# Attention: the turned probabilities in two pieces of 512 and 768 columns where there were three, the scores still in three matmul groups

## The edit

The list of pieces has two entries for a latent query block, key blocks 0 to 3 (512 columns) and 4 to 9 (768 columns), in place of three. The copies to pth, the subtractions to ptl and the signals between transposes, pth and ptl go by this list. The matmuls of the scores go by a list of their own, which keeps the three groups of 512, 512 and 256 columns; the first waits for the first low piece of n - 2, the other two for the second. The flush, and VectorE's wait for it, stand ahead of the piece that begins at key block 4, where they stood ahead of the one that began at key block 8.

```diff
--- before.py
+++ after.py
@@ -980,7 +980,11 @@
 
             def pieces(n):
 
-                return [(0, 2)] if is_ctx(n) else [(0, 4), (4, 8), (8, 10)]
+                return [(0, 2)] if is_ctx(n) else [(0, 4), (4, BLK)]
+
+            def spans(n):
+
+                return [(0, 2)] if is_ctx(n) else [(0, 4), (4, 8), (8, BLK)]
 
             cut = [sum(len(pieces(x)) for x in range(n)) for n in range(N + 1)]
 
@@ -1075,13 +1079,13 @@
                             pe.wait_ge(ret.head_in, 128)
                         if h == MH:
                             pe.wait_ge(ks_in, 64)
-                    for p, (k0, k1) in enumerate(pieces(n)):
+                    for p, (k0, k1) in enumerate(spans(n)):
                         if n >= 2:
                             if is_ctx(n - 2) and p:
 
                                 pe.wait_ge(lo_done, cut[n - 2] + 1)
                             else:
-                                pe.wait_ge(lo_done, cut[n - 2] + p + 1)
+                                pe.wait_ge(lo_done, cut[n - 2] + min(p, 1) + 1)
                         if n == heads.index(XB) + 1 and k0 == 8:
 
                             pe.wait_ge(ret.logged, ret.turns)
@@ -1094,7 +1098,7 @@
                 def transposes(n):
                     pe.wait_ge(exp_done, n + 1)
                     for k0, k1 in pieces(n):
-                        if k0 == 8 and flush_of(n):
+                        if k0 == 4 and flush_of(n):
                             flush(n)
                         for b in range(k0, k1):
                             tr = nc.tensor.transpose(S[n % 2][:, b * P:(b + 1) * P], probs[n % 2][:, b * P:(b + 1) * P], ident[:, :])
```

## What the kernel has to compute

```python
def attend(q, k, v):
    ...
    def block(qi):
        s = jnp.einsum('bkgqd,bksd->bkgqs', qi, k).astype(F32) * scale
        p = jax.nn.softmax(s, axis=-1).astype(v.dtype)
        return jnp.einsum('bkgqs,bkse->bkgqe', p, v)
```

## Where the time went without the edit

| | |
|---|---|
| time, median of 3 runs | 3587.6 us (3586.6 to 3588.74) |
| profiled execution, its own time | 3586.47 us |
| its span | 3584.6 us |
| TensorE matmul busy | 3425.6 us (96%) |
| VectorE busy | 2373.2 us (66%) |
| ScalarE busy | 1265.8 us (35%) |
| GpSimd busy | 792.3 us (22%) |
| mean granted TensorE clock | 0.985 |
| pth, 500 pieces, busy | 225.9 us on ScalarE |
| ptl, 500 pieces, busy | 265.1 us on VectorE |
| maxima, 180, busy | 247.1 us on VectorE |
| exponentials, 180, busy | 224.7 us on ScalarE |

### Its profile

One profiled execution on the slowest core, in us unless ns is written; L12 is line 12 of the kernel. 1 busy time (PEld: TensorE's weight loads), 2 busy tenths in 40 slices (PEclk: granted clock), 3 DMA queues, 4 the chain that ended last, 5 costly groups with the idle time before them and its releaser, 6 DMA issues. The chain is left out here.

```text
span 3584.6 us, 48645 instructions
## 1 busy us (share of the span) xinstructions
PE 3425.6 (96%) x18362; PEld 2915.6 (81%) x18362; DVE 2373.2 (66%) x3239; ACT 1265.8 (35%) x2135; POOL 792.3 (22%) x368
## 2 busy tenths in 40 slices
PE   7999889999989999999998899889999999999996
PEld 6888878888878888888887688779998788888884
DVE  7575556776178999989756533557883666666665
ACT  3331346677141111111222532356773322222222
POOL 3121210001322222222222211310013233232233
PEclk9999989999999999999999999999999999999998
DMA  5455462121112222222110324461212111111111
GB/s 220 138 182 191 138 197 65 53 57 59 48 57 83 72 75 70 70 70 70 36 40 25 144 103 150 138 201 38 55 52 77 43 47 47 47 50 50 41 47 47
DMA packets 95944, 304.19 MB, mean 85 GB/s; under 512 B 11584, under 2 KB 38336, under 8 KB 93632
## 3 DMA queue, kind: packets, MB, share of 16 engines
q1 hardware_dynamic: 95808, 302.33, 25.8%
HBM read 239.11 MB, written 63.18 MB: 84 GB/s over the span
## 5 line engine op out<-in xcount | busy, mean ns | idle before, releaser
L2057 DVE SCALAR_TENSOR_TENSOR xT<-down_acc,mod,xT 128x512 f32<-128x512 f32 (+1 forms) x840 | 541.7, 696 | 189.3 <-PE down_acc L183 186.9
L181 PE MATMUL up_acc<-h_hi,whi 128*128 128x512 f32 (+1 forms) x1720 | 637.5, 371 | 12.4 <-DVE h_lo L443 10.4
L182 PE MATMUL up_acc<-h_lo,whi 128*128 128x512 f32 (+1 forms) x1720 | 634.4, 369 | 0.0
L183 PE MATMUL up_acc<-h_hi,wlo 128*128 128x512 f32 (+1 forms) x1720 | 634.2, 369 | 0.0
L130 POOL TENSOR_TENSOR wlo<-raw,whi 128x1024 fp32r<-128x1024 f32 x133 | 339.2, 2551 | 1109.0 <-ACT whi L119 1109.0
L181 PEld LDWEIGHTS up_acc<-h_hi,whi 128*128 128x128 f32 x1720 | 325.4, 189 | 72.8 <-issue 10.3
L183 PEld LDWEIGHTS up_acc<-h_hi,wlo 128*128 128x128 f32 x1720 | 325.0, 189 | 54.2
L182 PEld LDWEIGHTS up_acc<-h_lo,whi 128*128 128x128 f32 x1720 | 325.4, 189 | 52.5
L1214 DVE TENSOR_REDUCE negmax<-scores 128x1 f32<-128x1280 f32 (+1 forms) x180 | 247.1, 1373 | 163.2 <-PE scores L1090 163.2
L1949 ACT ACTIVATE up<-up_acc 128x512 f32<-128x512 f32 (+1 forms) x210 | 115.8, 554 | 610.0 <-PE up_acc L183 610.0
L183 PE MATMUL down_acc<-hid_hi,first_wlo 128*128 128x512 f32 (+1 forms) x840 | 321.3, 383 | 0.0
(11 more groups left out here) (272 smaller groups left out, 6313.9 us busy)
## 6 DMA issues: line engine op xcount, KB each, us to landing
raw<-in_w_rest SPq DMA_DIRECT2D x112, 512.0 KB, 3.5
norm_buf<-in_w_ada SPq DMA_DIRECT2D x52, 768.0 KB, 4.5
first_raw<-in_w_rest SPq DMA_DIRECT2D x57, 512.0 KB, 3.6
proj_scratch<-stage SPq DMA_DIRECT2D x18, 640.0 KB, 3.6
raw<-in_w_first SPq DMA_DIRECT2D x21, 512.0 KB, 6.3
ada_raw<-in_w_ada SPq DMA_DIRECT2D x6, 1536.0 KB, 14.2
xT<-proj_scratch SPq DMA_DIRECT2D x4, 1920.0 KB, 8.4
xT<-in_xT SPq DMA_DIRECT2D x8, 640.0 KB, 19.2
```

What stands on the lines that cost most here:

```text
L181: nc.tensor.matmul(out, hi, xhi, start=start, stop=False)
L182: nc.tensor.matmul(out, hi, xlo, start=False, stop=False)
L183: return nc.tensor.matmul(out, lo, xhi, start=False, stop=stop)
L2057: nc.vector.scalar_tensor_tensor(xs, db[g % DB][:, :w], mod_of(layer, 5, m, c), xs, ALU.mult, ALU.add).then_inc(added, 1)
```

## A guess before measuring

Two nearly equal attention loops, TensorE's own work and the one through VectorE, were taken to bound the kernel. About 9 us without a flush plus 21 with, 30 at most, 26 after absorption, gave 3614 us, range 3600 to 3630.

## Timing with the edit

Run time went up by 1.0%.

| | before | after |
|---|---|---|
| time, median | 3587.86 us (3586.6 to 3588.74, 4 runs) | 3626.35 us (3624.96 to 3627.4, 4 runs) |
| ratio | | 1.0104, 95% interval 1.0091 to 1.0117 |
| span of the profiled execution | 3584.6 us | 3625.5 us |
| mean granted TensorE clock | 0.985 | 0.986 |

The kernel became 38.5 us slower. The clock did not change, and from the start of the second maximum of a layer's attention to the start of its last one the traces show 379.21 us before and 398.62 after in the first layer, 323.91 and 342.93 in the second: 19.4 + 19.0 = 38.4 us, so the loss lies in the attention. (These starts also show that the second layer's attention begins at about 2370 us, and not at about 2411 as said above.)

What follows compares the result with a forecast made beforehand.

Steps and rivals of the forecast that it cites:

- the loop through VectorE: In attention, maximum, low parts and scores of n + 2 form a loop nearly as long as TensorE's own work.
- the fixed costs saved: One each on ScalarE and VectorE; on VectorE a 768-column subtraction takes 0.94 us, both pieces 1.54 against 1.60, saving 0.06.
- steps with a flush cost most: Scores start 0.8 us later behind copy and 768 low columns; grouped-query steps cost 17.4 us in all, latent ones 3.8.
- folding hides the wait in steps without a flush: Attention steps with folding and no flush hide the later score release; grouped-query steps without folding get about 0.22 us longer.
- Latent steps without a flush: Latent-attention steps without folding get 0.07 us longer, since three products per group make TensorE later anyway.
- 30 us are the most, and some of it is absorbed: Whole kernel: 9 + 21, about 30 us at most; slack in the step after a lengthened one leaves 26 us.
- the later exponential does no harm: In attention the exponential starts later too, but still ends before the next transposes are due; no cost.

## Afterwards

### Why the prediction was mostly right, and where it was short

The main cause of the 38.5 us is that the second of the three matmul groups of the scores of n + 2, which overwrites columns 512 to 1023, can start only when a subtraction of 768 columns (the joined low piece) has ended, where one of 512 released it before. Moving that release alone, to the third of the three low pieces, took the kernel from 3587.1 to 3617.5 us. Most of the rest comes from steps with a flush, where the joined low piece also stands behind the larger high piece and the flush's copy: with only the low parts put back to three pieces the kernel took 3591.5 us, and with only the transposes, the flush and the high parts put back 3614.8 us.

- **That the loop through VectorE (maximum, low parts, scores of n + 2) binds, next to TensorE: right.** In grouped-query steps with neither folding nor flush, 3.81 us long before, the second score group started 3.26 us after the transposes began, just behind the low piece, whose end was forecast at 3.2 to 3.25, and its weights had waited 0.56 us for that piece. These steps grew to 4.08 us, by 0.27 us where 0.22 were forecast.
- **That the fixed costs saved are small: right.** The subtraction of 768 columns took 0.96 us (0.94 forecast), both pieces 1.54 us as forecast, 0.06 us less than three. With the scores released late but the subtraction still in three pieces, grouped-query steps without a flush took 4.14 us where the change made them 4.08: that is the 0.06 us.
- **That steps with a flush cost most: right, in size too.** The forecast was 0.76 and 0.5 us for grouped-query steps without and with folding, 0.6 and 0.2 us for latent ones, 21.2 us in all; the traces show 0.71, 0.41, 0.63 and 0.18 us, 19.8 us in all. The copy ended 2.59 us into the step (2.8 forecast) and the low piece 3.65 us (3.8 forecast).
- **That folding hides the wait in steps without a flush: wrong.** 29 grouped-query steps with folding (the small products that finish a pair and stand ahead of the scores) grew from 3.89 to 4.08 us each, about 6 us in all. The forecast gives no time for this. It would fit a step of the kernel before that has the two transposes of a flush in it as well. There the scores start 2.87 us in (2607.69 - 2604.82), and the weights of the second group go 3.18 us in without a wait:

```profile
2604.82 1.04 PE L1100 MATMUL scores<-ident,probs 128*128 128x128 f32 x8
...
2607.69 0.48 PE L1090 MATMUL scores<-ks,qh 128*128 128x512 f32 x1
...
2608.00 0.19 PEld L1090 LDWEIGHTS scores<-ks,qh 128*128 128x128 f32 x1
```

Without a flush, in the kernel after, the scores start 2.65 us in, and the weights of the second group wait 0.34 us until the low piece releases them at 3.27.
- **Latent steps without a flush: mis-sized in the same way.** Without folding, 0.07 us each were forecast and 0.18 us measured (4.25 to 4.43 us). In a latent step with a flush of the kernel before the second group goes about 3.2 us in, which fits the forecast; in one without a flush of the kernel after, its weights waited 0.33 us for the low piece. All the steps without a flush were forecast at 9 us and cost 18.6. The forecast also counted 60 such steps without folding; some of them, next to the context queries, behaved otherwise, and that region cost 1.1 us in all.
- **That 30 us are the most, and some of it is absorbed: wrong.** 4 us were taken off the sum for it. In both layers together the steps lengthened by 38.4 us and the time by 38.5 us. The eight kinds of step away from the context queries show no median below that of before; latent steps with folding and no flush, TensorE's longest, stayed at 4.47 us. Steps that gave something back stand only next to the context queries of the first layer, 1.6 us in all against the 2.7 that their neighbours lost, and among the first steps of the first layer, where long single waits shifted.
- **That the later exponential does no harm: borne out.** With the larger high pieces kept and only the low parts put back to three, the kernel took 3591.5 us, and steps without a flush were as short as before, but for nine in the first layer in which VectorE waited for the high parts.

The forecast of 3614 us was 12 us short, and its range, to 3630 us, held the time by 4 us. The missing 9.6 us of the steps without a flush and the 4 us taken off, less 1.4 us forecast too much for the flush, make up those 12 us.

In this kernel the flush's copy and the last 256 low columns share a PSUM bank, and VectorE's subtraction is ordered behind ScalarE's copy: the trace of the kernel after shows it idle for 0.35 us, until 2627.28 us, for a copy that runs from 2626.80 to 2627.18. The Trainium skill, page "PSUM — Partial Sum Buffer", section "PSUM bank collisions raise a hardware error", says that ScalarE and VectorE must not be in one bank on the same partitions at once, even when both only read and in different columns. What such an overlap would do, no run here shows. For this kernel the order means that a piece that reaches into the bank of the flush drags all its other columns behind that wait. With the low parts in three pieces, and 256 columns behind the wait, the steps with a flush cost 2.8 us more in all than before the change. With 768 columns behind it they cost 19.8 us more; the later release of the scores, moved alone, cost 6.5 us in these steps.

### What to carry to other kernels

A piece is also the grain in which a buffer is given back: before joining two, look at who overwrites the first half and whether that one is waited for last, because 0.06 us of subtraction saved per step was paid here with steps 0.18 to 0.27 us longer, in three of the four kinds without a flush. Keep columns that need one more wait (here the bank shared with a flush) in a piece of their own. When a step time is read from a trace, take it from a step of the same kind, since two extra transposes of some 0.11 us each were enough to hide a wait that 29 grouped-query steps had.

### What the runs showed that was not expected

Fewer and larger copies made ScalarE busier: three high pieces of 512, 512 and 256 columns in a row took 1.36 us together, although one of 512 alone takes about 0.6 and one of 256 about 0.37 us (sum 1.55), so pieces that follow each other at once overlap. Pieces of 512 and 768 took 0.60 and 0.81 us, and 1.41 us together in a step with folding of the kernel after: its transposes ended at 2621.76 us and the second copy started at 2621.80, so that the two no longer overlapped. In steps with a flush 0.28 us passed between the two while ScalarE waited for the last transposes. Over the kernel that is 233.0 us in 340 pieces against 225.9 us in 500.
